# Norm statistics summed on VectorE, and feed-forwards that start on the raw residual, in a two-layer hybrid decoder step

## The edit

The statistics: VectorE adds the chunks up to the seventh (into `mean_sb`) and their squares (into row 1 of `rstd`); TensorE multiplies the sums once, and the eighth chunk once. For n = 1, 2, 4 (`raw_first`) the feed-forward's first group then runs on the raw residual times g, split into `raw_high` (over x_low) and `raw_low` (over x), with two more columns that hold -g and b. Its blocks are corrected behind: (W'(g z) + mean * W'(-g)) / std + W'b. It runs over input chunks outside and the four blocks inside, and the second group likewise, on the normed x, into banks 4 to 7. The weights of the second slot are split within the norm. The mixes (n = 0, 3) and the end (n = 5) wait for the normed x as before.

```diff
+        def raw_first(n):
+            return split_x(n) and n % 3 != 0
...
+        def next_use(n):
+            return (n // 3, WOUT_USE + 3) if n % 3 == 1 else (n // 3 + 1, 1)
...
+                def opening(g):
+                    k = base + g
+                    pe.wait_ge(low_done, halves_before(l, k) + 2)
+                    halves = [[w(k, i).rearrange("p (c f) -> p c f", c=KC) for w in (high, low)] for i in range(2)]
+                    n = 3 * l + j if j else 3 * l - 1
+                    if g:
+                        pe.wait_ge(var_done, n + 1)
+                    for c in range(KC):
+                        if g:
+                            pe.wait_ge(low_x_ready, (n + 1) * KC + c + 1)
+                            x_parts, cols = (x_high[:, c, :], x_low[:, c, :]), TOK
+                        else:
+                            pe.wait_ge(raw_low_done, nth_raw(n) * KC + c + 1)
+                            x_parts, cols = (raw_high[:, c, :], raw_low[:, c, :]), TOK + 2
+                        for q in range(2):
+                            for i, full in enumerate((gate_full, up_full)):
+                                wh, wl = (w[:, c, q * P:(q + 1) * P] for w in halves[i])
+                                last = product(banks[4 * g + 2 * q + i][:, 0:cols], wh, wl, *x_parts, c == 0, c == KC - 1)
+                                if c == KC - 1:
+                                    last.then_inc(full, 1)
+                        if g == 0 and c < KC - 1:
+                            last.then_inc(raw_used, 1)
+                        if g == 0 and c == 0:
+                            stats(n, True)
                 def group(k, done, n0):
                     for q in range(2):
-                        if not isinstance(n0, int) or f or n0 + q >= 2:
+                        if f and isinstance(n0, int) and n0 == 4:
+                            pe.wait_ge(hidden_done, f * FC + q + 1)
+                        elif not isinstance(n0, int) or f or n0 + q >= 2:
...
+            def stats(n, last):
+                if last:
+                    pe.wait_ge(sq_done, (n + 1) * KC)
+                    summed, squared = z[:, KC - 1, :], ln_squares[:, (KC - 1) % 2, :]
+                else:
+                    pe.wait_ge(sq_added, (n + 1) * (KC - 2))
+                    summed, squared = mean_sb[:, :], rstd[:, 1, :]
+                part(banks[6][:, 0:TOK], mean_w, summed, start=not last, stop=last)
+                done = part(banks[7][:, 0:TOK], mean_w, squared, start=not last, stop=last)
+                if last:
+                    done.then_inc(stat_done, 1)
             def residual(n, y_chunk):
-                def stats(g):
-                    pe.wait_ge(sq_done, n * KC + g + 1)
-                    mm(banks[6][:, 0:TOK], mean_w, z[:, g, :], start=(g == 0), stop=(g == KC - 1), skip_group_check=True)
-                    mm(banks[7][:, 0:TOK], mean_w, ln_squares[:, g % 2, :], start=(g == 0), stop=(g == KC - 1),
-                       skip_group_check=True).then_inc(stat_done, 1)
                 for g in range(KC):
                     if g >= 2:
                         pe.wait_ge(z_done, n * KC + g - 1)
                     y_chunk(g, banks[4 + g % 2][:, 0:TOK]).then_inc(y_full, 1)
-                    if g:
-                        stats(g - 1)
-                stats(KC - 1)
+                stats(n, False)
+                if not raw_first(n):
+                    stats(n, True)
...
                     act.wait_ge(z_done, n * KC + g + 1)
-                    if n * KC + g >= 2:
-                        act.wait_ge(stat_done, n * KC + g - 1)
+                    if g >= 2:
+                        act.wait_ge(sq_added, n * (KC - 2) + max(g - 2, 1))
                     go(ln_squares[:, g % 2, :], z[:, g, :], ACT.Square).then_inc(sq_done, 1)
+                    if raw_first(n):
+                        go(raw_high[:, g, 0:TOK], z[:, g, :], ACT.Copy, scale=params[:, n // 3, n % 3 * 8 + g:n % 3 * 8 + g + 1])\
+                            .then_inc(raw_high_done, 1)
                 norm(n)
             def norm(n):
                 l, i = n // 3, n % 3
+                if raw_first(n):
+                    ahead_l, ahead_k = next_use(n)
+                    split_high(ahead_k, landed_value(ahead_l, ahead_k), (0,))
                 act.wait_ge(var_done, n + 1)
                 go(rstd[:, 0, :], rstd[:, 0, :], ACT.Sqrt).then_inc(std_done, 1)
+                if raw_first(n):
+                    go(warm[:, :], warm[:, :], ACT.Silu)
+                    split_high(ahead_k, landed_value(ahead_l, ahead_k), (1,))
                 for c in range(KC):
                     act.wait_ge(norm_done, n * KC + c + 1)
                     affine = dict(bias=params[:, l, 24 + i * 8 + c:25 + i * 8 + c],
                                   scale=params[:, l, i * 8 + c:i * 8 + c + 1])
+                    if raw_first(n):
+                        act.wait_ge(*raw_free(n, c))
                     go(x[:, c, :], z[:, c, :], ACT.Identity, **affine).then_inc(x_ready, 1)
                     if split_x(n):
                         go((x_high if i else mix_x_high)[:, c, :], z[:, c, :], ACT.Identity, **affine).then_inc(high_x_ready, 1)
-                if i != 0 and n < 3 * DEPTH - 1:
-                    go(warm[:, :], warm[:, :], ACT.Silu)
...
+                def opening():
+                    split_high(base + 2, landed_value(l, base + 2), (0,))
+                    for q in range(2):
+                        act.wait_ge(scaled, 2 * (f - 1) + q + 1)
+                        go(silu[:, q, :], silu[:, q, :], ACT.Silu, bias=tails[:, 2 * q, 1:2]).then_inc(silu_done, 1)
+                    split_high(base + 2, landed_value(l, base + 2), (1,))
+                    for q in range(2):
+                        n = f * FC + 2 + q
+                        act.wait_ge(gate_full, n + 1)
+                        act.wait_ge(hidden_ready, n - 1)
+                        go(silu[:, q, :], banks[4 + 2 * q][:, 0:TOK], ACT.Silu).then_inc(silu_done, 1)
...
+            def tail_columns(n):
+                g_b = params[:, n // 3, :].rearrange("p (w n) -> p w n", n=24)[:, 0:2, n % 3 * 8:n % 3 * 8 + 8]
+                for i, sign in ((0, -1.0), (1, 1.0)):
+                    step(ts(raw_high[:, :, TOK + i], g_b[:, i, :], sign, None, ALU.mult))
+                    mark(stt(raw_low[:, :, TOK + i], g_b[:, i, :], sign, raw_high[:, :, TOK + i].bitcast(F32),
+                             ALU.mult, ALU.subtract))
+            def raw_low_of(n, c):
+                at_ = n % 3 * 8 + c
+                dve.wait_ge(raw_high_done, nth_raw(n) * KC + c + 1)
+                stt(raw_low[:, c, 0:TOK], z[:, c, :], params[:, n // 3, at_:at_ + 1], raw_high[:, c, 0:TOK].bitcast(F32),
+                    ALU.mult, ALU.subtract).then_inc(raw_low_done, 1)
+            def rescaled(dst, ps, tail):
+                step(copy(tail, ps[:, TOK:TOK + 2]))
+                step(stt(dst, mean_sb[:, :], tail[:, 0:1], ps[:, 0:TOK], ALU.mult, ALU.add))
+                return tt(dst, dst, rstd[:, 0, :], ALU.mult)
+            def add_up(n, c):
+                dve.wait_ge(z_done, n * KC + c + 1)
+                dve.wait_ge(sq_done, n * KC + c + 1)
+                if c > 1:
+                    dve.wait_ge(sq_added, n * (KC - 2) + c - 1)
+                total, squared = mean_sb[:, :], rstd[:, 1, :]
+                settle()
+                mark(tt(total, z[:, 0, :] if c == 1 else total, z[:, c, :], ALU.add))
+                tt(squared, ln_squares[:, 0, :] if c == 1 else squared, ln_squares[:, c % 2, :], ALU.add).then_inc(sq_added, 1)
             def residual(n, factor, ahead):
+                if raw_first(n):
+                    tail_columns(n)
                 for g in range(KC):
                     ahead(g)
+                    if g and raw_first(n):
+                        raw_low_of(n, g - 1)
+                    if g >= 2:
+                        add_up(n, g - 1)
                     dve.wait_ge(y_full, n * KC + g + 1)
                     stt(z[:, g, :], banks[4 + g % 2][:, 0:TOK], factor, x[:, g, :], ALU.mult, ALU.add).then_inc(z_done, 1)
-                dve.wait_ge(stat_done, (n + 1) * KC)
+                if raw_first(n):
+                    raw_low_of(n, KC - 1)
+                dve.wait_ge(stat_done, n + 1)
                 copy(mean_sb[:, :], banks[6][:, 0:TOK]).then_inc(mean_done, 1)
                 dve.wait_ge(mean_done, n + 1)
                 ts(v, v, 0.0, EPS / ALPHA ** 2, ALU.max, ALU.add).then_inc(var_done, 1)
                 dve.wait_ge(std_done, n + 1)
                 step(nc.vector.reciprocal(v, v))
+                if raw_first(n):
+                    split_low(*next_use(n))
                 for c in range(KC):
                     if c in pool_chunks(n):
                         dve.wait_ge(sub_done, pool_chunks_to(n, c))
...
+                def hidden(n, q, value):
+                    h, both = silu[:, q, :], silu[:, q:q + 1, :]
```

(53 more changed lines are left out.)

10 lines of the change are left out of this document (7 added, 3 removed).

## The computation

```python
def layer_norm(x, g, b):
    mu = jnp.mean(xf, -1, keepdims=True)
    var = jnp.mean(jnp.square(xf - mu), -1, keepdims=True)
    return ((xf - mu) * lax.rsqrt(var + EPS) * g + b)
def swiglu(x, wg, wu, wd):
    return (jax.nn.silu(x @ wg) * (x @ wu)) @ wd
# each layer:
x = layer_norm(ALPHA * x + 0.5 * swiglu(x, ffn_1), ...)   # n = 0, 3
x = layer_norm(ALPHA * x + mix(x), ...)                   # n = 1, 4
x = layer_norm(ALPHA * x + 0.5 * swiglu(x, ffn_2), ...)   # n = 2, 5
```

## Where the time went without the edit

| | |
|---|---|
| median of 3 runs | 1460.16 us (1459.8 to 1461.14) |
| the profiled execution | 1459.3 us, span 1457.5 us |
| mean granted TensorE clock | 0.939 |
| busy: PE / DVE / ACT / POOL | 89% / 55% / 36% / 6% |

### Profiler output for the unedited kernel

The page is one execution under the profiler, slowest core; times in us unless marked ns, Lnnn a source line. Parts: engine busy times, 40 slices in busy tenths (PEclk is TensorE's granted clock), DMA queues, the critical chain, the costliest instruction groups (busy, mean ns, idle before and its releaser), DMA issues.

```text
span 1457.5 us, 24721 instructions
## 1 busy us (share of the span) xinstructions
PE 1302.7 (89%) x9806; PEld 1146.9 (79%) x9806; DVE 806.6 (55%) x1531; ACT 523.8 (36%) x768; POOL 94.5 (6%) x160
## 2 busy tenths in 40 slices
PE   6999997997777989999799999799877787999994
PEld 5999996564455789999799999775545566999993
DVE  5555547765565265554565553678464644555433
ACT  3433435222343153433354333433133434343331
POOL 9000001001000010000200000100100001000001
PEclk9999998998889989999989999899987898999997
DMA  7654573756072225545635555576522522554540
GB/s 255 207 191 144 159 227 128 243 180 211 10 215 67 79 98 190 192 139 160 213 120 174 173 159 178 187 229 203 178 94 89 144 77 96 174 173 155 160 120 30
DMA packets 254823, 226.70 MB, mean 156 GB/s; under 512 B 12628, under 2 KB 234946, under 8 KB 254594
## 3 DMA queue, kind: packets, MB, share of 16 engines
q1 hardware_dynamic: 250530, 220.79, 47.6%
q0 software_dynamic: 4192, 4.53, 0.9%
HBM read 221.42 MB, written 3.86 MB: 155 GB/s over the span
## 4 chain that ended last, share of the span: by engine, by line
PE 80%; DVE 11%; issue 3%; SPq 2%; ACT 2%; DMA 1%; POOL 0%; DVEq 0%; ACTq 0%
PE bank L717 21%; PE bank L718 20%; PE bank L719 20%; PE bank L639 7%; PE bank L880 3%; PE bank L942 1%; PE bank L726 1%; PE bank L727 1%; SPq L405 1%; DVE bc_pages L1846 1%; PE bank L992 1%; DVE bc_pages L1863 1%; DVE rstd L1746 1%; SPq L414 1%; DVE w_low L1447 1%
## 5 line engine op out<-in xcount | busy, mean ns | idle before, releaser
L717 PE MATMUL bank<-x_high,w_low 128*128 128x264 f32 x1408 | 408.0, 290 | 26.7 <-DVE x_low L1429 22.6
L718 PE MATMUL bank<-x_low,w_high 128*128 128x264 f32 x1408 | 404.7, 287 | 0.0
L719 PE MATMUL bank<-x_high,w_high 128*128 128x264 f32 x1408 | 404.2, 287 | 0.0
L1447 DVE TENSOR_TENSOR w_low<-weights,w_high 128x2048 fp32r<-128x2048 f32 (+1 forms) x172 | 347.8, 2039 | 69.7 <-ACT w_high L1161 53.8
L717 PEld LDWEIGHTS bank<-x_high,w_low 128*128 128x128 f32 x1408 | 270.4, 192 | 30.9 <-issue 27.9
L718 PEld LDWEIGHTS bank<-x_low,w_high 128*128 128x128 f32 x1408 | 271.5, 193 | 0.0
L719 PEld LDWEIGHTS bank<-x_high,w_high 128*128 128x128 f32 x1408 | 269.9, 192 | 0.0
L717 PE MATMUL bank<-hidden_high,w_low 128*128 128x264 f32 x704 | 204.9, 291 | 0.0
L719 PE MATMUL bank<-hidden_high,w_high 128*128 128x264 f32 x704 | 200.0, 284 | 0.0
L718 PE MATMUL bank<-hidden_low,w_high 128*128 128x264 f32 x704 | 199.6, 284 | 0.0
L1203 ACT ACTIVATE w_high<-weights 128x2048 fp32r<-128x2048 f32 (+1 forms) x88 | 163.8, 1861 | 6.3 <-DMA weights<-in_ffn_wu_dram 6.1
(11 more groups left out here) (311 smaller groups left out, 1694.5 us busy)
## 6 DMA issues: line engine op xcount, KB each, us to landing
weights<-in_ffn_wg_dram SPq DMA_DIRECT2D x44, 1024.0 KB, 5.2
weights<-in_ffn_wu_dram SPq DMA_DIRECT2D x44, 1024.0 KB, 7.5
weights<-in_ffn_wd_dram SPq DMA_DIRECT2D x64, 704.0 KB, 5.9
weights<-in_w_in_dram SPq DMA_DIRECT2D x20, 1024.0 KB, 5.9
bc_pages<-in_cache_bc_kv_dram SPq DMA_DIRECT2D x128, 128.0 KB, 2.3
ring<-in_cache_bs_kv_dram SPq DMA_DIRECT2D x96, 128.0 KB, 2.1
ring<-in_cache_bw_kv_dram SPq DMA_DIRECT2D x12, 512.0 KB, 4.0
weights<-in_cache_bs_kv_dram SPq DMA_DIRECT2D x32, 128.0 KB, 2.4
```

Of the source, the lines that this page charges most:

```text
L717: mm(out, w_low, v_high, start=start, stop=False)
L718: mm(out, w_high, v_low, start=False, stop=False)
L719: return mm(out, w_high, v_high, start=False, stop=stop)
L1447: tt(low(k, half), raw(k, half), high(k, half).bitcast(F32), ALU.subtract).then_inc(low_done, 1)
```

## Forecast, written ahead of the run

TensorE's work and waits were taken to bound the kernel (busy 89%, 80% of the chain). 1459.3 less 28.8 (fewer statistics) and 18.0 (raw openings) gave 1412.5, so 1413 us; range 1402 to 1432.

## Measured

The kernel now needs 2.6% less time.

| | before | after |
|---|---|---|
| median | 1459.98 us (4 runs) | 1421.36 us (1419.27 to 1423.44, 4 runs) |
| ratio, 95% interval | | 0.9741 (0.9729 to 0.9752) |
| the profiled execution | 1459.3, span 1457.5 us | 1419.27, span 1417.5 us |
| granted clock | 0.939 | 0.949 |

What follows compares the result with a forecast made beforehand.

Steps and rivals of the forecast that it cites:

- Part 1: Chunk loops of all six sublayers: six of eight statistics pairs go from each loop, saving 28.8 us in all.
- my 1.0 and 1.3: Loop end of n = 2: z 1.0 us late; TensorE's first pair, waiting for the sum, starts at t = 1.3.
- The 0.25 for n = 0 and 3: Loop end of n = 0 and 3: VectorE's additions make its work 0.25 us late for the eighth chunk.
- Part 2: Feed-forward openings behind n = 1, 2, 4 on the raw residual: 6.4, 5.2 and 6.4 us saved, 18.0 in all.
- 2.45, 1.2 and 2.55: TensorE's waits in the opening, in us: for x_low of chunk 0, first up block's correction, second half split.
- The turns with GpSimd: In the opening's norm, VectorE's and GpSimd's operations exclude each other, delaying the first product by 1.55 us.
- two more columns each are 0.1 in all: In the opening's first group, the two extra columns cost TensorE 0.1 us over the other seven chunks.
- the 11.6 us per group: TensorE's time for one group in the steady part of the feed-forward, taken from the trace before.
- Rival 1: Clock falls in TensorE's new short gaps; in the last gap up to 4.5 us, three times: 1426; 15%.
- Rival 2: In the openings GpSimd and VectorE hold each other up less: 3 x 1.55 us less, 1408; 12%.
- Rival 3: Boundaries yield nothing, the chain statistics to corrections ends as late as today: 5 to 6 us more each, 1431; 10%.
- Rival 4: Chunk loop bound by its VectorE and ScalarE chain: slower, 1478, 3%; milder form, 8.5 us per chunk, 1428, 5%.

Runs made afterwards that it cites:

- part 1 alone: The kernel before with only the summed statistics, rows of 264 and feed-forwards on the normed x: 1423.66 us, ratio 0.9748.

## Afterwards

### Why the prediction was right, and its miss of 8 us

**Part 1.** 28.8 forecast, 29.2 measured in the changed kernel's loops: 5.4 each in n = 0, 3, 5, 4.1 in each mix, 4.8 in n = 2. VectorE was 0.6 us late with z 8 of n = 2 and TensorE's first pair about 1.0, against my 1.0 and 1.3: the cover ran out where I said. The 0.25 for n = 0 and 3 did not show. With the 0.6 in part 2, where the prediction had it, part 1 measured 29.8.

**Part 2.** 18.0 forecast, 17.4 measured, or 16.8 by the prediction's own bookkeeping. That this is so close is luck in part, since errors offset each other. The waits were 1.8, 1.0 and 2.35 us against 2.45, 1.2 and 2.55, which is 1.05 better per boundary; the low clock behind the last of them took some 1.4 back in n = 1 and 2, and the six slower blocks about 0.56 per boundary, by my estimate (6 x 0.093). The turns with GpSimd were priced right where they count, on the first product: 6.5 us behind the reciprocal by my sum, 6.3 in the trace (ScalarE's x starts at 715.09). The halves themselves wait less than I let them (0.85) and the products the rest.

**The failed step** is the sentence that priced the wider rows at "two more columns each are 0.1 in all", and with it the 11.6 us per group that I carried over unasked. The two columns are nothing; the rows of 266 that they force on x_low and x make the gate and up matmuls of all four feed-forwards slower. The 64 blocks between my marks lose 6.0 us, and at the same 0.093 us all 88 would lose 8.2. With this term the sum is 1421. That it then meets the median is again luck in part, by the offsets of part 2; the layout alone cost 6.0 us in the run with rows of 266. None of my rivals had the term: I looked at what is queued, and not at where the operands lie.

**Rival 1**, the clock in the short gaps, came in small. The clock held in the gaps of 1.8 and 1.0 us. Behind the gap of 2.35 it fell in n = 1 and 2, not in n = 4. Which places it takes is chance as far as the runs show: two other kernels here keep the same gap (2.17 to 2.21 us idle), and in the one with rows of 272 it fell behind n = 4 alone, in the one without the subtraction behind all three. That is six of nine; in the three kernels that split the second half first, where the gap is gone, it is none of nine. The windows of the changed kernel after it, n = 2 and n = 4:

```profile
735.00:739.00 4.00, 3.98 (x22) 3.98 (x23) 3.86 (x7) 2.24 (x3) 0.00 (x0) 0.63 0.29 103
1221.00:1225.00 4.00, 3.90 (x32) 3.90 (x32) 3.86 (x8) 2.32 (x3) 0.00 (x0) 1.00 0.32 114
```

It was low for some 3.4 us, not for the 9.04 of the earlier trace rows, and cost about 1.4 us each (z 8 to the 6th product: 44.08 against 42.73 here, 44.12 against 42.64 with rows of 272). I had taken the price from the one row of a long pause. **Rival 2** falls: the first product came 6.3 us behind the reciprocal, and without the subtraction 4.9. **Rival 3** falls: the boundaries gave 16.8 to 17.4 of the 18.0; but the raw opening as a whole gave little more than part 1 alone, since the rows that it needs cost 6 to 8 us, and part 1 alone had 4.5 us of the clock's at the same boundaries. **Rival 4** falls: the loops keep TensorE's pace but for the 0.6 us in n = 2 and 0.8 in each mix (26.53 us, and 25.72 with part 1 alone).

The Trainium skill states that a VectorE instruction with two SBUF inputs contends with a GpSimd instruction that reads SBUF (SBUF — State Buffer, "Who interferes with whom"). The 5.34 us with and the 4.49 without GpSimd's subtractions agree with it.

### What to carry to other kernels

When a tensor gets a few columns more, compare the pace of every stream that reads it or its neighbours in memory, also in code that did not change: 1.9 ns per matmul cost 6.0 us between the marks, a third of the 18 that the raw opening was to bring. A wait that is filled moves to the next thing in an engine's queue, and there the order of two independent pieces (here a weight split and a correction) can be worth more than the part that was added: 12.0 us here, against the 2 of the raw opening as first built. Measure each half of a change alone: here one half gave 36 us where the whole gave 38.6, and the other needed two small repairs (1423.66 to 1405.65 us) to give its 18.

### What the runs showed that I had not expected

- TensorE's stream of 264-column matmuls took between 92.80 and 94.29 us per 768 matmuls, by the place of the tensors: a shift of x_low by 8 bytes costs 0.64 us, rows of 266 instead of 264 in x_low 1.07, rows of 272, whole multiples of 64 bytes, still 0.85 with the shift behind x. What the rule is stays open.
- The same pause of TensorE of 7.5 us was followed by a low clock of very different length: in the kernel before the 20 us from z 8 on had a mean granted clock of 0.66, in part 1 alone 0.83. That is 1.5 us per boundary, with the same work behind the pause. Why is open; both lengths occur in one and the same execution of the kernels with moved rows.
- A gap of 2.35 us in a busy stream let the clock fall in six of nine like places, over three kernels.
